# Rotary embedding with the cosine product left in its PSUM bank, and projections scheduled three groups sooner

## What was changed

The cosine product is written in place, into the PSUM bank of the projection; the add reads it there, and only the add gives the bank back. The counter `rope_done` gives way to the banks' own counters, `kc` goes. In the plan, a bank stays open until the add, the spreading of keys is queued behind the unit's last swap (tb 3 of the queries) and not its sixth, the units' projections are due three groups sooner (units 1 and 2 too), 24 and not 15 units of projection work come before the first scores, and while a unit is not ready by the plan's model its first scores are held and other work is put before them.

```diff
@@ bank
         if self.in_turn:
             ...
+            while k in self.open_bank:
+                self.flush_held(self.held[0][0])
             return k
+        while all(k in self.open_bank for k in self.banks):
+            self.flush_held(self.held[0][0])
@@ qk_step
-        if m == 0 and tb == 1:
+        if m == 0 and tb == 3:
             self.sp.append(("keys", u))
         self.made[("u", u)] += 1
-        self.open_bank.remove(k)
-        at = self.charge("dve", 0.69) + 3.0 / 0.2155
-        self.free_at[k] = self.charge("dve", 0.69)
+        at = self.charge("dve", 0.69) + 4.2 / 0.2155
+        self.charge("dve", 0.69)
 
         def add():
             ...
-            done = self.charge("dve", 0.8, at) + (4.6 / 0.2155 if m == 1 else 0.0)
+            done = self.free_at[k] = self.charge("dve", 0.7, at)
+            self.open_bank.remove(k)
+            if m == 0 and tb == 3:
+                done = max(done, at + 5.0 / 0.2155)
@@ scores
+        while self.unit_done.get(u, 0.0) > self.now() and self.run(1.0, lambda: self.pick(i)):
+            pass
         self.stall(self.unit_done.get(u, 0.0))
@@ attention
-        add(0, 5, 8.0, *unit(1))
+        add(0, 2, 8.0, *unit(1))
+        add(0, 10, 8.0, *unit(2))
         add(0, 12, 8.0, *slab(2))
-        add(0, 13, 8.0, *unit(2))
         for u in range(3, 12):
             jp, g = UNITS[u]
-            add(max((jp - 1) * 40 + (-1, 28, 36)[g], 0), jp * 40 + 8 * g - 3, 8.0, *unit(u))
+            add(max((jp - 1) * 40 + (-1, 28, 36)[g], 0), jp * 40 + 8 * g - 6, 8.0, *unit(u))
...
-        self.run(15.0, lambda: self.pick(0))
+        self.run(24.0, lambda: self.pick(0))
@@ tensor: first scores of a unit
-                        e.wait_ge(rope_done, max(plan.added[plan.number_of[(u, 0, tb)]] for tb in range(4)))
+                        for s, v in latest([("qk", u, 0, tb) for tb in range(4)]):
+                            e.wait_ge(s, v)
@@ rotated
-            of = [kc[n % 3], ksw[n % 3]]
+            of = [where(("qk", u, m, tb)), ksw[n % 3]]
@@ vector
-                    if n >= 3:
-                        e.wait_ge(rope_done, plan.added[n - 3])
-                    e.tensor_tensor(out=kc[n % 3], in0=where(key), in1=cosT[tb], op=ALU.mult).then_inc(taken(key)[0], 1)
+                    e.tensor_tensor(out=where(key), in0=where(key), in1=cosT[tb], op=ALU.mult).then_inc(kc_done, 1)
...
-                    e.wait_ge(*taken(("qk", u, m, tb)))
+                    e.wait_ge(kc_done, n + 1)
...
-                    e.tensor_tensor(out=to, in0=of[0], in1=of[1], op=ALU.add).then_inc(rope_done, 1)
+                    e.tensor_tensor(out=to, in0=of[0], in1=of[1], op=ALU.add).then_inc(taken(("qk", u, m, tb))[0], 1)
@@ sync: swap
-                        e.wait_ge(rope_done, plan.added[n - 3])
+                        e.wait_ge(*taken(("qk", *plan.blocks[n - 3])))
```

More of the change, by code:

```diff
@@ L534, in build_program @@
         ks_done = sem("ks_done")
+        kc_done = sem("kc_done")
         swapped = sems("swapped", 3)
-        rope_done = sem("rope_done")
         keys_in = sem("keys_in")
@@ L626, in build_program @@
         wgrp = [bfv(o, 64) for o in (O_C1 + 4928, O_C1 + 4992, O_C1 + 5056, O_SM + 192)]
-        kc = [f32v(O_WR + 2048 + i * 512, 512) for i in range(3)]
         ks = [bfv(o, 256) for o in (O_WR + 3584, O_WR + 3840, A + 38912)]
@@ L1068, in _ @@
                     if g == 0:
-                        e.wait_ge(rope_done, 96)
+                        for s, v in latest([("qk", *b) for b in plan.blocks]):
+                            e.wait_ge(s, v)
                     e.activation(out=mixedT[:, g, tb * 512:(tb + 1) * 512], in_=where(key), func=AF.Copy,
@@ L1497, in _ @@
                     u = at
-                    e.wait_ge(rope_done, max(plan.added[plan.number_of[(u, 1, tb)]] for tb in range(4)))
+                    for s, v in latest([("qk", u, 1, tb) for tb in range(4)]):
+                        e.wait_ge(s, v)
                     if u < 4:
```

## The program it belongs to

```python
proj = h @ w_in[l]
u_pool, q, k, v, g_pool, g_attn = jnp.split(proj, split_pts, axis=-1)
...
q = apply_rope(q.reshape(B, S, N_HEADS, HEAD_DIM), cos, sin)   # xf * cos + rot(xf) * sin
k = apply_rope(k.reshape(B, S, N_HEADS, HEAD_DIM), cos, sin)
...
o, lse = dilated_window_attention(q[:, :, hs], k[:, :, hs], v[:, :, hs], dil, radius)
...
mix = (jax.nn.sigmoid(g_pool) * y_pool + jax.nn.sigmoid(g_attn) * y_attn) @ w_out[l]
x = x + rms_norm(mix, norm_mix_post[l])
h2 = rms_norm(x, norm_ffn_pre[l])
f = (jax.nn.silu(h2 @ w_ffn_gate[l]) * (h2 @ w_ffn_up[l])) @ w_ffn_down[l]
x = x + rms_norm(f, norm_ffn_post[l])
```

## The kernel as it stood

| Stretch, us | PE busy, us | DVE busy, us | granted PE clock |
|---|---|---|---|
| 0 to 80 (start) | 58.34 | 48.64 | 0.98 |
| 80 to 140 | 53.73 | 36.60 | 0.91 |
| 140 to 200 | 50.63 | 37.08 | 0.91 |
| 200 to 260 | 42.81 | 41.39 | 0.89 |
| 260 to 320 | 57.41 | 38.61 | 1.00 |
| 320 to 380 | 49.28 | 27.82 | 0.91 |
| 380 to 440 | 45.53 | 33.74 | 0.89 |
| 440 to 500 | 54.48 | 10.49 | 1.00 |
| 500 to 1172 | 661.91 | 237.08 | 1.00 |

### Profiler output for the unedited kernel

How to read it: one execution, slowest core, us unless ns; L and a number is a source line. 1 busy time by engine, 2 the same in 40 slices (tenths; PEclk the granted TensorE clock), 3 DMA queues, 4 the chain that set the end, 5 groups by cost and what they waited for, 6 DMA issues and landing times.

```text
span 1172.5 us, 20220 instructions; the slowest of 8 cores (1164.9 to 1172.5 us)
## 1 busy us (share of the span) xinstructions
PE 1074.1 (92%) x6695; PEld 588.0 (50%) x6800; DVE 511.5 (44%) x685; ACT 416.1 (35%) x818; POOL 324.2 (28%) x709
## 2 busy tenths in 40 slices
PE   3979789689888868999999999999999999999997
PEld 2847365347565468544444444444444444444443
DVE  4755756766627731134334777521212121132222
ACT  5513145145343338822222788611111111121111
POOL 6625367566727665300100000011111000000000
PEclk9989989889989989999999999999999999999999
DMA  9653533334323540561500553264444320133331
GB/s 241 158 108 69 99 64 77 73 68 92 72 46 77 114 91 3 76 123 19 90 1 31 198 186 126 55 108 73 72 73 83 62 36 1 73 108 108 111 119 58
DMA packets 49446, 100.92 MB, mean 86 GB/s; under 512 B 7968, under 2 KB 20384, under 8 KB 49216
## 3 DMA queue, kind: packets, MB, share of 16 engines
q0 software_dynamic: 18768, 36.31, 19.4%
q1 hardware_dynamic: 30576, 63.30, 18.0%
HBM read 100.24 MB, written 16.78 MB: 100 GB/s over the span
## 4 chain that ended last, share of the span: by engine, by line
PE 67%; DMA 8%; DVE 7%; issue 6%; ACT 5%; SPq 3%; POOL 2%; DVEq 0%; ACTq 0%; POOLq 0%
PE ps L708 38%; PE ps L947 13%; DMA arena<-arena 6%; PE ps L770 6%; DMA arena<-x 2%; PE ps L898 2%; PE ps L892 2%; DVE arena L1214 2%; ACT arena L1093 2%; POOL arena L1407 2%; PE ps L782 2%; SPq L1505 2%; PE ps L837 2%; DVE arena L1203 1%; DVE arena L1196 1%
## 5 line engine op out<-in xcount | busy, mean ns | idle before, releaser
L708 PE MATMUL ps<-arena 128*128 128x512 bf16 x2865 | 663.1, 383 | 8.8 <-DVE arena L1203 3.7
L708 PEld LDWEIGHTS ps<-arena 128*128 128x128 bf16 x2944 | 286.6, 99 | 330.2 <-issue 16.7
L1407 POOL TENSOR_SCALAR_AFFINE_SELECT arena<-arena 128x128 bf16<-128x128 bf16 (+2 forms) x576 | 225.9, 425 | 152.0 <-ACT arena L1024 151.3
L1024 ACT ACTIVATE arena<-ps 128x448 bf16<-128x448 f32 (+1 forms) x160 | 91.1, 570 | 209.2 <-PE ps L837 207.9
L947 PE MATMUL ps<-arena 128*128 128x512 bf16 x690 | 151.4, 379 | 0.7
L1311 DVE TENSOR_TENSOR arena<-ps,arena 128x512 bf16<-128x512 f32 x76 | 52.6, 692 | 207.5 <-PE ps L708 206.8
L1214 DVE TENSOR_TENSOR arena<-arena 128x512 bf16<-128x512 f32 x96 | 99.7, 1047 | 66.1 <-DMA arena<-arena 65.6
L1143 ACT ACTIVATE arena<-ps 128x512 f32<-128x512 f32 x76 | 45.4, 597 | 213.0 <-PE ps L708 212.9
L1355 POOL DMA_DIRECT2D arena<-w_fg x22 | 12.2, 554 | 369.5 <-PE ps L708 369.5
L947 PEld LDWEIGHTS ps<-arena 128*128 128x128 bf16 x704 | 68.9, 98 | 83.1
L1196 DVE TENSOR_TENSOR arena<-ps,arena 128x512 bf16<-128x512 f32 x96 | 65.9, 687 | 76.1 <-PE ps L708 75.5
(11 more groups left out here) (85 smaller groups left out, 772.8 us busy)
## 6 DMA issues: line engine op xcount, KB each, us to landing
arena<-x SPq DMA_DIRECT2D x32, 512.0 KB, 5.8
y<-arena SPq DMA_DIRECT2D x31, 512.0 KB, 2.9
arena<-arena SPq DMA_DIRECT2D x192, 64.0 KB, 2.0
arena<-y SPq DMA_DIRECT2D x16, 512.0 KB, 4.2
arena<-w_qk POOLq DMA_DIRECT2D x24, 256.0 KB, 5.4
arena<-arena SPq DMA_DIRECT2D x48, 128.0 KB, 3.2
arena<-w_fg POOLq DMA_DIRECT2D x22, 256.0 KB, 4.2
arena<-w_fu POOLq DMA_DIRECT2D x22, 256.0 KB, 4.9
```

Of the source, the lines that this page charges most:

```text
L708: m = e.matmul(where(key), lhsT=lhs, rhs=rhs, start=(c == 0), stop=(c == 7))
L1024: e.activation(out=PT[i % 6][:, 0:w], in_=where(("S", i))[:, 0:w], func=AF.Exp, scale=0.125).then_inc(taken(("S", i))[0], 1)
L1407: m = e.affine_select(out=v, in_=v, pattern=pattern, compare_op=ALU.is_ge, fill=nought, base=base, channel_multiplier=slope)
```

## A guess before measuring

TensorE was taken to set the pace in the attention stage, losing time to waits and lowered clock. From 1177 us, 30 us of gain off and 16 us of new waits and clock on made 1163 us, range 1138 to 1187 us.

## On the chip

New time over old: 1.0222, so slower.

The changed kernel takes 1201.38 us (median of 4 executions, 1199.6 to 1208.2), against 1176.85 us before: a ratio of 1.0222, 95% interval 1.0173 to 1.0272. It is a loss of 1.7 to 2.7%. The profiled execution took 1201.73 us, its slowest core's span is 1200.2 us. The mean granted clock of the eight cores rose from 0.973 to 0.983, and the time rose all the same.

The account below looks back on a forecast made before the run.

Parts of the forecast that it names:

- The gain: TensorE in the attention stage: half of 31 us of waits and half of 29 us of clock loss recovered, 30 us.
- The clock's 29 us: Attention stage: time lost to lowered clock, summed over its stretches, about 29 us, of which 14 us was to be recovered.
- The price: PSUM banks held from cosine product to add: new waits for banks and lower clock give back about 16 us.
- About 4 us longer for each block: Rotary chain: each of 88 blocks holds its bank about 4 us longer, through the swap to the add.
- The add may fall towards 0.69 us, but VectorE isn't the limit: Rotary add, one operand in PSUM: may fall from 1047 ns towards 0.69 us, up to 34 us of VectorE's time.
- The way to the other side: Three banks held: TensorE waits 0.5 us at each of 160 groups, clock falls oftener, about 1205 us; over 2% slower: 0.12.

## Review

### Why the prediction was wrong

It forecast 1163 us, a gain, and 1201.38 us was measured, outside its range of 1138 to 1187 us. The main cause of the loss is the hold of the bank: each projection block kept its PSUM bank until the add, 6.69 us from the start of its sine product and not 1.28 us, and with four banks for everything the score groups then waited 37.1 us for banks of projections (6.1 us before; means over the cores). With every instruction and bank in the changed order but the bank given back after the cosine product, the kernel ran at 0.985 of the time before (0.976 to 0.993); with the hold put back and the product still in SBUF it ran at 1.026.

- The gain. Half of 31 us of waits and half of 29 us of clock loss were to be recovered, 30 us. The size came out: with the schedule changed, and planned for banks that come back early, the kernel took 1152.18 us, 0.971 of the time before (0.965 to 0.978), which is 26 to 41 us of 1177. (On the changed kernel's own lists, made for the hold, with the bank given back early it was 8 to 28 us.) The split did not. The first scores' waits fell nearly whole, from 25.6 to 1.9 us (means over the cores). The clock's 29 us was too high: it also counts time in which TensorE stood idle and which is already among the waits. From 80 to 540 us the clock stood at half speed for 57.0 us before, and TensorE was busy in 38.2 us of it; half of that, about 19 us by estimate, is what the clock cost. With the schedule alone it was busy at half speed for 17.6 us, so the clock cost about 9 us, 10 us less.
- The price. The bank's longer hold was to give back about 16 us, in waits for banks and in clock. This is the step that failed: the term was named, with the right mechanism, but it was mis-sized. In the same order of every engine the kernel took 1160.83 to 1177.17 us with the bank given back early and 1201.38 us with the hold, 24 to 41 us more, one and a half to two and a half times the estimate. Against the schedule planned without the hold, 1152.18 us, it is 49 us, three times. On the order of TensorE in the kernel before, the hold alone took 1214.83 us, 1.024 of the time before.
- "About 4 us longer for each block": nearly right; 5.4 us were measured from the cosine product to the add. What was missing was a comparison with the banks that there are. By estimate, 88 blocks times 5.4 us are 475 bank-us; the scores of the changed kernel ran from 91.4 to 510.8 us, which on four banks is 1678 bank-us. The change asked for 28% of all bank time in the stage, on top of banks that were taken 59% of it. On average there was still room, 78% taken after. But TensorE's list is in order, so that one score group without a bank holds up everything behind it, and while score groups waited for a projection's bank all four banks were taken, but for at most 1.8 us.
- Of the 49 us, the traces of the two kernels (hold, and schedule alone) put 37 us into idle TensorE (112.2 us of the span against 75.6) and 13 us into its busy time (1088.0 against 1074.9), of which 11.7 us stand on the line of the projections. Most of that is the clock: 41 matmuls of this line took over 500 ns, against 9 with the schedule alone (the median is 379 ns in both). Over all cores TensorE was busy at half speed for 33.6 us with the hold and 17.6 us without; by estimate half of the difference, 8 us, is lost.
- "The add may fall towards 0.69 us, but VectorE isn't the limit": it fell only from 1047 to 939 ns, and the second half of the sentence held.
- The way to the other side was that scores run through the banks that are left, wait 0.5 us at each of 160 groups, and the kernel takes 1205 us. This is what happened in kind, and a time over 2% slower was given 12%. That 1205 us lies so near 1201.38 us is luck: 160 times 0.5 us is 80 us, which with the gain of 30 us makes 1227 us. Measured were 25 score groups that waited about 1.5 us each (37.1 us over 25.4 gaps, none over 3.3 us in the profiled core). The clock was to fall more often: it fell about as often as before (9.6 times against 9.2, means over the cores), for 35.3 and not 57.0 us in all.

The Trainium skill, "Perfetto Trace Analysis", section "Optimization Strategy", says that the same gap coming again for a stretch on the engine that should be saturated can mean that SBUF or PSUM is short for the next tile. The changed kernel agrees: in its 29 waits of scores for the add, none over 3.2 us, all four banks were taken for all but 0.4 of the 40.3 us.

Open: with the hold on the 48 key blocks alone the kernel took 1198.16 us, 1.018 of the time before, most of the loss. The waits of scores for key blocks' banks grew from 17.1 to 29.8 us; the cost of a hold is not a sum over blocks, and what decides where it falls was not isolated.

### What to carry to other kernels

Before any gain is counted, set a longer hold of a PSUM bank against the bank time that there is: extra hold times blocks, against banks times the stage's length, on top of what is taken already. Here 28% on top of 59% cost 24 to 49 us and ate a gain of some 30. One case gives no threshold, and an average under 100% is no safety: the banks ran out for moments at 78%. Where a step waits for a DMA, consider copying the product out and giving the bank back ahead of that wait, even if the later add is dearer for it; here that was worth it. A lost clock and a wait can be the same microseconds: count as the clock's only the time in which the engine was busy. When one edit bundles a schedule with a change of resources, try each alone: the better kernel here, 1152.18 us, was one half of the change.

### What the runs showed of the hardware

The place of the product does matter, for GpSimd. The page's group of the mask selects, first of the changed kernel, then of the kernel with the same order and hold but the product in SBUF:

```profile
L1415 POOL TENSOR_SCALAR_AFFINE_SELECT arena<-arena 128x128 bf16<-128x128 bf16 (+2 forms) x576 | 186.3, 357 | 203.6 <-ACT arena L1033 203.0
```

```profile
L1418 POOL TENSOR_SCALAR_AFFINE_SELECT arena<-arena 128x128 bf16<-128x128 bf16 (+2 forms) x576 | 213.2, 403 | 186.2 <-ACT arena L1034 185.6
```

With one operand of the add in PSUM a select took 357 ns in the mean and 436 ns at most; with both in SBUF 403 ns and at most 1808 ns. In the kernel before, whose add also read both from SBUF, the mean was 425 ns and the longest 1973 ns. Over the eight cores of that kernel 408 of 4608 selects took over 600 ns, and every one of them overlapped an add in time; in the changed kernel none took that long, though 853 overlapped an add. So some selects stand still while VectorE's add reads two SBUF operands. The Trainium skill, "SBUF — State Buffer", section "Who interferes with whom", says that a VectorE instruction with two SBUF inputs contends with a GpSimd instruction that reads SBUF, and that one with at most one SBUF input, outside its modes that use two ports, does not; these numbers agree. In time it was too small to show here: 1201.38 us with the product in PSUM and 1207.31 us without, with overlapping intervals of their ratios.

In these runs the clock followed the length of TensorE's gaps more than their sum. In the profiled core of the kernel before, TensorE waited 24.6 us for first scores in four waits of up to 8.1 us, and 80 to 100 us ran at a mean granted clock of 0.74, a mix of its levels of 1.2 and 2.4 GHz; in the changed kernel it waited 40.3 us on the same line in 29 waits of up to 3.2 us, and the same stretch ran at 0.91. The table has all gaps of TensorE over 0.15 us that fall between 80 and 540 us, and the time in which the lower level was granted; the matmuls of the kernel as a whole are the same in all three.

| Kernel (means over cores) | gaps, us in all | longest gap, us | at the lower level, us |
|---|---|---|---|
| before | 65.2 | 9.1 | 57.0 |
| changed | 73.9 | 3.5 | 35.3 |
| hold on key blocks only | 76.6 | 7.1 | 53.8 |
